# Embedding gate on unnormed rows: gain in the weights, root as the sigmoid's scale, and a new order at the end of the experts

## What was changed

- The gain `g_ple` goes into the gate's weights: it is loaded as a column for each chunk of 128 inputs (`gain_pT`, 128x8), `gate_hi` scales each of the eight chunks in its copy, and `split_gate` multiplies and subtracts chunk by chunk.
- `turn_f` transposes `h_in` itself, after the expert additions (`moe_ready`). The row's reciprocal root becomes the sigmoid's scale in `gates_out`. `norm_in` on VectorE keeps only the reciprocal; `f_norm` is gone.
- Inputs of tiles 0 and 1 are turned ahead of the last down product, on TensorE, ScalarE and VectorE; the split inputs get a buffer for each of four tiles.
- Biases and expert additions are reordered on VectorE, and projections, biases and `turn_f(0)` on TensorE.
- SP loads the gain and the sample rows' inputs first, after a wait for the last block's first piece, and stores the outputs in POOL's place. For the last tile the root's table is loaded right behind the sigmoid.

```diff
+            sp.wait_ge(half_used, piece(nb - 1, 0) + 1)
+            with nc.allow_non_contiguous_dma(reason="a column of gains for each chunk"):
+                sp.dma_start(gain_pT[:], g_ple[0].rearrange("(c p) -> p c", p=P)).then_inc(gain_landed, 16)
+            sp.dma_start(ple_in_s[:], p_sample[0, :, 0, :]).then_inc(ple_landed, 16)
             for w in range(2):
                 sp.wait_ge(hi_ready, piece(nb - 1, 2 * w + 1) + 1)
...
-            sp.wait_ge(half_used, piece(nb - 1, 11) + 1)
-            sp.dma_start(gain_p[:], g_ple[0:1, :].to_broadcast([P, D])).then_inc(gain_landed, 16)
-            sp.dma_start(ple_in_s[:], p_sample[0, :, 0, :]).then_inc(ple_landed, 16)
...
+            for t in range(TILES):
+                sp.wait_ge(y_final, t + 1)
+                sp.dma_start(tokens(y_p, y_s, t), h_in[0:ROWS[t], t, :]).then_inc(out_stored, 16)
+            sp.wait_ge(out_stored, 16 * TILES)
...
-                    mine(nc.scalar.activation(sg[0:R, w], gate_banks(t, R)[:, w], ACT.Sigmoid), sg_ready)
+                    mine(nc.scalar.activation(sg[0:R, w], gate_banks(t, R)[:, w], ACT.Sigmoid,
+                                              scale=f_stat[0:R, 8 * t + 1:8 * t + 2]), sg_ready)
...
+                if t == NT:
+
+                    mine.settle()
+                    mine(nc.scalar.activation(st[:, 4:5], st[:, 0:1], ACT.Sqrt, scale=1.0 / D, bias=EPS))
...
-                nc.scalar.activation(wg_hi[w][:], raw[w][:], ACT.Copy).then_inc(wg_hi_ready, 1)
-
+                for c in range(KC):
+                    last = nc.scalar.activation(wg_hi[w][:, c, :], raw[w][:, c, :], ACT.Copy, scale=gain_pT[:, c:c + 1])
+                last.then_inc(wg_hi_ready, 1)
+
+            inputs(0)
+            inputs(1)
+            y_out(nb - 2, piece(nb - 1, 11) + 1)
...
-                mine(nc.vector.reciprocal(st[:, 1:2], st[:, 0:1]))
-                mine.settle()
-                mine(nc.vector.scalar_tensor_tensor(f_norm[0:R, :], h, st[:, 1:2], gain_p[0:R, :], ALU.mult, ALU.mult), f_normed)
+                mine(nc.vector.reciprocal(st[:, 1:2], st[:, 0:1]), f_rstd)
...
-                mine(nc.vector.tensor_tensor(wg_lo[w][:], raw[w][:], wg_hi[w][:].bitcast(F32), ALU.subtract), wg_lo_ready)
-
+                for c in range(KC):
+                    last = nc.vector.scalar_tensor_tensor(wg_lo[w][:, c, :], raw[w][:, c, :], gain_pT[:, c:c + 1],
+                                                          wg_hi[w][:, c, :].bitcast(F32), ALU.mult, ALU.subtract)
+                mine(last, wg_lo_ready)
...
             turn_inputs(0)
-            for t in range(TILES):
-                if t + 1 < TILES:
-                    turn_inputs(t + 1)
-                down_bias(t)
-                if t + 1 < TILES:
-                    project(t)
+            turn_inputs(1)
+            pe.wait_ge(gate_ready, 2 * nb)
+            down(nb - 1, 0, first_bank=0, aT=(xg_hi, xg_lo))
+            down_bias(0)
+            turn_inputs(2)
+            turn_inputs(3)
+            project(0)
+            down_bias(1)
+            turn_inputs(4)
+            project(1)
+            down_bias(2)
+            project(2)
+            down_bias(3)
+            project(3)
             turn_f(0)
-            project(TILES - 1)
+            down_bias(4)
+            project(4)
```

More of the change, by code:

```diff
@@ L1333, in hybrid_layer @@
     emb = scratch("emb", [P, TILES, D])
-    f_norm = scratch("f_norm", [P, D])
+    squares = scratch("squares", [P, D])
     sg = scratch("sg", [P, D])
[L1336 to L1342, removed]
+    fT_hi = [scratch(f"fT_hi_{i}", [P, KC, P], F32R) for i in range(2)]
+    fT_lo = [scratch(f"fT_lo_{i}", [P, KC, P], F32R) for i in range(2)]
+    assert o <= LOOP
+    o = AT_HI
+    pT_hi = [scratch(f"pT_hi_{i}", [P, PC, P], F32R) for i in range(NT)]
+    pT_lo = [scratch(f"pT_lo_{i}", [P, PC, P], F32R) for i in range(NT)]
+    o = BIAS + D * 4 + PLE * 4
+    gT = [scratch(f"gT_{i}", [E, P]) for i in range(NT)]
     f_stat = scratch("f_stat", [P, 8 * TILES])
-    assert o <= LOOP
+    assert o <= BIAS + 2 * D * 4 - 64
     b_down_landed, h_in_landed, ple_landed = sem("b_down_landed"), sem("h_in_landed"), sem("ple_landed")
@@ L1589, in norm_in @@
                 if t >= 1:
-                    act.wait_ge(fT_banked, t)
-                mine(nc.scalar.activation(f_norm[0:R, :], h_in[0:R, t, :], ACT.Square, accum_out=st[:, 0:1]))
+                    mine.settle()
+                mine(nc.scalar.activation(squares[0:R, :], h_in[0:R, t, :], ACT.Square, accum_out=st[:, 0:1]))
                 mine.settle()
@@ L1615, in norm_out @@
                 st = f_stat[0:R, 8 * t:8 * t + 8]
+                if t == NT:
+                    mine.settle()
+                    mine(nc.scalar.activation(st[:, 4:5], st[:, 0:1], ACT.Sqrt, scale=1.0 / D, bias=EPS))
                 act.wait_ge(out_ready, halves_before(t + 1))
[L1617 removed]
+                mine.settle()
+                mine(nc.scalar.activation(squares[0:R, :], h_in[0:R, t, :], ACT.Square, accum_out=st[:, 2:3]))
                 mine.settle()
@@ L1630, in _ @@
             y_out(nb - 1, piece(nb, 3) + 1, 0)
-            inputs(0)
-            inputs(1)
+            inputs(2)
+            inputs(3)
+            embedding(0)
             gate_hi(1)
-            for t in range(2, TILES):
-                embedding(t - 2)
-                inputs(t)
-            embedding(TILES - 2)
+            embedding(1)
+            inputs(4)
+            embedding(2)
+            embedding(3)
+            f_hi(0)
             norm_in(0)
-            embedding(TILES - 1)
-            f_hi(0)
+            embedding(4)
             norm_in(1)
@@ L1809, in _ @@
             split_gate(0)
-            for t in range(TILES):
[L1811 to L1814, removed]
-            add_experts(0)
-            dve.wait_ge(gain_landed, 96)
-            norm_in(0)
-            f_lo(0)
-            add_experts(1)
-            norm_in(1)
-            for t in range(TILES):
+            add_bias(0)
+            inputs(2)
+            inputs(3)
+            add_bias(1)
+            inputs(4)
+            split_gate(1)
+            add_bias(2)
+            add_experts(0)
+            add_bias(3)
+            f_lo(0)
+            norm_in(0)
+            add_bias(4)
+            add_experts(1)
+            dve.wait_ge(gain_landed, 96)
+            for t in range(TILES):
+                if t >= 1:
+                    norm_in(t)
                 if t + 1 < TILES:
```

57 lines of the change are left out of this document (25 added, 32 removed).

## What the kernel has to compute

```python
h = h + mix
h = h + moe(rmsnorm(h, g_moe).reshape(b_ * s_, D_MODEL), w_router, b_router,
            w_gu, b_gu, w_dn, b_dn).reshape(b_, s_, D_MODEL)
gate = jax.nn.sigmoid(rmsnorm(h, g_ple) @ w_ple_gate)
h = h + gate * (ple.astype(h.dtype) @ w_ple_proj)
# after the layer:
y = rmsnorm(h, g_final)
```

## Where the time went without the edit

| | |
|---|---|
| time, median of 3 runs | 1621.52 us (1621.28 to 1621.65) |
| profiled execution | 1619.65 us |
| its span | 1618.0 us |
| TensorE busy in the span | 1507.9 us (93%) |
| VectorE, ScalarE busy | 1236.3 us (76%), 1017.6 us (63%) |
| mean granted TensorE clock | 0.938 |

### Profiler output for the unedited kernel

The page is one execution under the profiler, slowest core; times in us unless marked ns, Lnnn a source line. Parts: engine busy times, 40 slices in busy tenths (PEclk is TensorE's granted clock), DMA queues, the critical chain, the costliest instruction groups (busy, mean ns, idle before and its releaser), DMA issues.

```text
span 1618.0 us, 20972 instructions
## 1 busy us (share of the span) xinstructions
PE 1507.9 (93%) x6907; PEld 1247.8 (77%) x6907; DVE 1236.3 (76%) x1015; ACT 1017.6 (63%) x949; POOL 188.1 (12%) x242
## 2 busy tenths in 40 slices
PE   5997979749999999999999999999999999999686
PEld 4886868637888888888888888888888888887475
DVE  5134352657999888899988889998988999888474
ACT  4224341236777777777777777777777777777144
POOL 6000000320111101111111111111111110110000
PEclk8997579669999999999999999999999999999798
DMA  9311121637999999999999999999999999996311
GB/s 313 131 60 31 38 106 62 218 137 300 384 368 365 372 377 372 365 377 376 357 377 376 367 369 380 366 361 381 373 375 368 380 366 368 371 345 235 156 69 40
DMA packets 108185, 466.41 MB, mean 288 GB/s; under 512 B 18051, under 2 KB 23691, under 8 KB 75387
## 3 DMA queue, kind: packets, MB, share of 16 engines
q1 hardware_dynamic: 92490, 443.63, 72.6%
q0 software_dynamic: 15040, 21.07, 3.7%
q10 hardware_dynamic: 624, 1.31, 0.3%
HBM read 458.02 MB, written 24.96 MB: 298 GB/s over the span
## 4 chain that ended last, share of the span: by engine, by line
PE 74%; DVE 2%; ACT 1%; issue 1%; DMA 1%; POOL 0%; DVEq 0%; ACTq 0%; POOLq 0%
PE bank L1871 29%; PE bank L1874 14%; PE bank L1892 14%; PE bank L1897 7%; PE bank L78 3%; PE bank L1863 2%; PE bank L1853 2%; PE bank L1842 2%; DVE h_in L1763 1%; PE bank L1957 1%; DMA expert_rows<-y_sb,idx_out 1%; PE bank L1984 0%; DVE f_norm L1772 0%; DMA xg<-hn_rows,idx_in 0%; DVE wg_lo L1805 0%
## 5 line engine op out<-in xcount | busy, mean ns | idle before, releaser
L1657 DVE TENSOR_TENSOR pair_lo<-w_slot,pair_hi 128x2048 fp32r<-128x2048 f32 x384 | 870.4, 2288 | 115.0 <-ACT pair_hi L1490 115.0
L1490 ACT ACTIVATE pair_hi<-w_slot 128x2048 fp32r<-128x2048 f32 x384 | 736.9, 1921 | 259.3 <-PE bank L1874 176.9
L1871 PE MATMUL bank<-pair_hi,xg_hi 128*128 128x512 f32 x1024 | 274.7, 390 | 0.8 <-issue 0.8
L1871 PE MATMUL bank<-pair_hi,xg_lo 128*128 128x512 f32 x1024 | 274.5, 390 | 0.0
L1874 PE MATMUL bank<-pair_lo,xg_hi 128*128 128x512 f32 x1024 | 273.9, 389 | 0.0
L1871 PEld LDWEIGHTS bank<-pair_hi,xg_hi 128*128 128x128 f32 x1024 | 192.7, 188 | 41.7 <-issue 1.5
L1871 PEld LDWEIGHTS bank<-pair_hi,xg_lo 128*128 128x128 f32 x1024 | 192.8, 188 | 40.2
L1874 PEld LDWEIGHTS bank<-pair_lo,xg_hi 128*128 128x128 f32 x1024 | 192.3, 188 | 40.0
L1892 PE MATMUL bank<-pair_hi,aT_hi 128*128 128x512 f32 x496 | 135.8, 395 | 0.0
L1897 PE MATMUL bank<-pair_lo,aT_hi 128*128 128x512 f32 x496 | 133.0, 390 | 0.0
L1892 PE MATMUL bank<-pair_hi,aT_lo 128*128 128x512 f32 x496 | 132.9, 390 | 0.0
(11 more groups left out here) (298 smaller groups left out, 1503.7 us busy)
## 6 DMA issues: line engine op xcount, KB each, us to landing
w_slot<-in_w_gu SPq DMA_DIRECT2D x256, 1024.0 KB, 7.1
w_slot<-in_w_dn SPq DMA_DIRECT2D x128, 1024.0 KB, 7.1
raw<-in_w_in SPq DMA_DIRECT2D x3, 2048.0 KB, 23.4
y_in<-expert_rows SPq DMA_DIRECT2D x3, 2048.0 KB, 10.1
raw<-in_w_o SPq DMA_DIRECT2D x2, 2048.0 KB, 8.7
raw<-in_w_ple_gate SPq DMA_DIRECT2D x2, 2048.0 KB, 9.8
uq<-in_x_prompt SPq DMA_DIRECT2D x4, 512.0 KB, 7.9
h_rows<-uq SPq DMA_DIRECT2D x4, 512.0 KB
```

Source lines behind the costliest of these rows:

```text
L1490: nc.scalar.activation(pair_hi[pair(b, k)][:], w_slot[k + down][:], ACT.Copy).then_inc(hi_ready, 1)
L1657: mine(nc.vector.tensor_tensor(pair_lo[pair(b, k)][:], w_slot[k + down][:], pair_hi[pair(b, k)][:].bitcast(F32), ALU.subtract), lo_ready)
L1871: nc.tensor.matmul(bank[:, n, :], x[:, c, :], w_hi[:, n * CB:(n + 1) * CB], start=False, stop=False)
```

## Measured

Run time went down by 1.7%.

The changed kernel took 1594.64 us (median of four runs, 1592.43 to 1594.79) against 1621.59 on the same chip: 27.0 us less, a ratio of 0.9826 with a 95% interval of 0.9813 to 0.9838. The forecast was 1595.9, a gain of 25.6. The profiled execution took 1594.79, its span 1593.2.

The account below looks back on a forecast made before the run. The prediction took TensorE's idle waits, chiefly for normed rows, and the low clock behind them as the bound. Gains of 18.3, 6.1 and 1.2 make 25.6: 1621.52 - 25.6 = 1595.9 us, range 1591 to 1602.

Parts of the forecast that it names:

- Front part: From 1477 us to the first gate product: that product starts at 1521.9 instead of 1540.2, a gain of 18.3 us.
- The two split steps: Second gate half's weights: high part on ScalarE taken as 4.9 us, low part on VectorE as 5.2.
- Costs counted at nothing: SP's queue ahead of the last down product: later weight loads stay hidden by 1 us, the gain load costs 0.
- a wait of ScalarE on w_slot in the last block: Sign that would show the prediction wrong: ScalarE waiting there for the down weights.
- the single elements: Gain load of 1,024 single elements on SP's queue: bound 4.1 us of packets, counted 0, up to 2 kept for the range.
- Gate part: First to last gate product: TensorE needs 58.9 us instead of 65.0, a gain of 6.1.
- the rival in which VectorE's and ScalarE's loop stays the bound: Gate part: period stays near the old one, 1.1 us more for each of four tiles, 1600.4 us; 13 in 100.
- End: After the last sigmoid: the last root's table load runs under VectorE's two half-row steps, a gain of 1.2 us.
- Output from SP's queue: Output stores at the program's end, on SP's queue instead of POOL's: between 0 and 0.3 us, counted 0.
- The likeliest case: Whole kernel: the forecast of 1595.9 us holds, with its own range 1593 to 1599; 61 in 100.
- The inner range: Whole time of 1593 to 1599 us, from the bounds on high part, low part, gain load, output and slow stretch.
- the clock's 3.3: Front part: 3.3 us charged for half clock behind the wait for bias 2; without the slowdown 1593.2, a clock rival's low end.

Follow-up runs that it names:

- the wait filled: Changed kernel with 16 extra matmuls, result unused, in TensorE's 3.8 us wait ahead of the bias of tile 3: 1589.55 us.
- The old order: Changed kernel with TensorE, ACT and DVE back in the sequence of the kernel before, its arithmetic and queues kept: 1603.71 us.
- early gate weights: Changed kernel with SP's wait, gain load and sample's embedding load behind b_down's load: 1591.39 us; the same with the high part made earlier: 1585.11 us.
- the second execution: The changed kernel run once more without any edit, in a later group: 1592.60 us against 1621.46 for the kernel before.

## Looking back

### Why the prediction was right, point by point

- **Front part (18.3 forecast, 17.6 measured).** Its mechanism holds step by step: no idle time between the last down product and the down bias of tile 0, full clock from there until the wait, one wait of 3.8 us (4.1) for bias 2, under which the clock falls, half clock behind it (0.51 granted, the lower of the two levels, 1.2 GHz) for 6.8 us (7.0 x 0.47 was charged; 6.8 x 0.49 is the same 3.3), and the wait filled shows that the price is the clock's, since it goes when TensorE is kept busy. The two split steps came within 0.2 us of the values taken between the bounds. What is missing of the 18.3 is the later start of the last down product, the next point. The old order shows that the gain has two halves that the forecast had not separated.
- **Costs counted at nothing.** This step failed: the down weights were not hidden. The forecast had the last down product start 0.7 us after the zero, and it started at 1.6. The prediction had named this as a sign of being wrong, a wait of ScalarE on w_slot in the last block, and it came. In the seven traces of kernels with SP's wait and the gain's load ahead of the gate weights the product starts at 1.5 to 2.5; in the two that differ by early gate weights it starts at 0.4 (in before, without turned inputs ahead of it, at 0.2). So the wait and the small loads behind it cost 1.1 to 2.1. The prediction had filled the queue at 370 GB/s from 1446.3 on, without a hole, and had let the weights land 4.8 us after their issue; but 1.6 us of SP's own issues stand between the end of the wait and the first gate load, and the landing grew to 8.5. How much of that growth is the later start and how much the company of the other loads stays open. By one trace the wait alone costs 0.9 (1.3 against 0.4) and the single elements, for which up to 2 us were kept, the rest. The Trainium skill's rule (DMA: Bandwidth & Descriptors, Rules for kernel authors) that a strided last dimension is taken apart into one descriptor for each element gives no price. The trace agrees with it: between 1440 and 1475 it has 1,412 packets under 512 bytes, against 195 where the gain's load stands later, and the 1,024 elements landed in 2.4 us.
- **Gate part (6.1 forecast, 6.5 measured).** The clock is 1.00, and 58.5 us are the ten halves and the turns. TensorE has one wait in it, 0.2 us for tile 1's additions. The forecast had them end 1.7 us ahead of their turn; it had left out that VectorE has tile 0's reciprocal ahead of bias 4, and that this waits for ScalarE's root and its table load. The chain that ended last shows it (start, us, what):

```profile
1524.88 1.28 ACT L1593
...
1526.41 0.16 DVE f_stat L1785
1526.58 1.12 DVE h_in L1767
```

That this cost no more than 0.2 us is luck: the 1.7 us happened to cover nearly all of it. From there on the loop is as the forecast feared. VectorE takes 12.3 us a tile (its additions start at 1536.92, 1549.28 and 1561.58), TensorE 11.8; but tile 2's additions end 2.8 us ahead of their turn, and of this lead 1.8 are left at tile 4. So the rival in which VectorE's and ScalarE's loop stays the bound didn't come, and in every variant of the changed kernel above the gate part took 58.1 to 58.6 us.
- **End (1.2 forecast, 1.0 measured).** The table load now starts while DVE's last half-row steps run. ACT's timeline has it right behind the last sigmoid:

```profile
1585.83 0.68 ACT L1613 ACTIVATE sg<-bank,f_stat 8x512 f32<-8x512 f32 x1 [0.82 <-PE bank L78]
1586.52 1.28 ACT L1622 ACT_TABLE_LOAD   x1
```

- **Output from SP's queue (0, bound 0.3; measured 4.4).** This is the term of the sum that was mis-sized. The trace of before had the place to look: POOL's last store is issued at 1611.69 and lands 2.1 us later, and its timeline ends with this row, 5.8 us before the span's end at 1618.0:

```profile
1611.69 0.55 POOL L1478 DMA_DIRECT2D out<-h_in  x1 [7.37 <-DVE h_in L1800]
```

From the multiplication's end to the issue it is 0.28, from there to the landing 2.1: 2.4 of the 6.6 us. The other 4.2 lay open. The prediction bounded the difference of two issues and put nothing on what POOL's program does behind its last store; the runs show its DRAIN there, 3.8 us against SP's 0.007, and 0.6 for issue and landing.
- **Sum.** Behind the zero the forecast was 3.9 us short (29.5 against 25.6), or 2.0 in the second execution (140.9 - 113.3 = 27.6): the stores' 4.4 less what SP's wait and, in the second, the longer slow stretch took. The whole time came nearer than that, 27.0 against 25.6, with the part ahead of the zero 4.7 us later in the profiled execution; that nearness is luck, since it comes from what the change does not touch. In the later group the unaltered kernel gained 28.9 (1621.46 - 1592.60). The likeliest case came, and the stated range of 1591 to 1602 held the time in both groups. The inner range did not follow from its bounds: the low ends of high part, output and slow stretch take 1.2 from 1595.9, which is 1594.7 and not 1593, and without the clock's 3.3 the time would be 1592.6, not 1593.2. The measured 1594.64 lies just below what the bounds gave.

### What to carry to other kernels

Work out the last microseconds of a program like any other stretch: subtract the last compute instruction's end from the span's end, and if issue and landing don't fill it, look at what each engine still does behind its last wait. Here it paid to let POOL's program end early and to leave the last store to SP. A wait put on a load queue can cost what the queue would have carried meanwhile, and it is paid by the loads behind it, not by the one that waits. Where a wait of TensorE is followed by half clock, look for the producer that can go earlier before anything else: two steps moved forward gave 6.8 us where the wait itself was 3.8.

### What the runs showed of the hardware

POOL's program ends with a DRAIN of 3.4 to 4.4 us, SP's with one of 0.007 us behind its last wait. A last store issued and waited for by POOL ended the program 4.4 us later than one on SP's queue, in two kernels and both directions; with SP doing the waiting, 2.7 of that stayed, since POOL's DRAIN starts only with its last issue. The length of the slow stretch behind one and the same wait of 3.8 us is not fixed: 6.8 and 9.0 us at half clock in two executions. And 16 unneeded matmuls in a wait of 3.8 us made the stretch behind the down product shorter by 2.3 to 3.5 us.
